# Stick-breaking attention: cumulative sums as two single-pass products, value products ahead of the log weights

## The edit

The running sums' operands are split into a high part (`sp_hi`, `later_hi`, copied to float32r by ScalarE) and a low part (`sp_lo`, `later_lo`, the difference, by VectorE), and the float32 product with each becomes two float32r products. The masks are copied once to float32r. TensorE does the value products of a turn ahead of its log weights instead of behind them, and GpSimd's two tasks change places in its loop. GpSimd's running sum now waits for the low part of the one before.

```diff
@@ TensorE @@
-                if b >= 0:
-                    pe.wait_ge(masked, masks_before[i + 1])
-                else:
-                    pe.wait_ge(sp_done, i + 1)
-                mm = pe.matmul(L[0:keys, 0:T - t0], neg_tri[0:keys, 0:keys], sp[i % NSP][0:keys, 0:T - t0],
-                               start=False, stop=True, skip_group_check=True)
+                pe.wait_ge(sp_lo_done, i + 1)
+                for half in (sp_hi[i % 2], sp_lo[i % 2]):
+                    mm = pe.matmul(L[0:keys, 0:T - t0], neg_tri_r[0:keys, 0:keys], half[0:keys, 0:T - t0],
+                                   start=False, stop=True, skip_group_check=True)
                 if b != 3:
                     t1 = P * (b + 1)
-                    pe.wait_ge(later_done, masks_before[i - 1])
-                    mm = pe.matmul(L[0:keys, t1 - t0:T - t0], neg_one[:, 0:keys], later[h % 2][:, t1:T],
-                                   start=False, stop=True, skip_group_check=True)
+                    pe.wait_ge(later_lo_done, masks_before[i - 1])
+                    for half in (later_hi[h % 2], later_lo[h % 2]):
+                        mm = pe.matmul(L[0:keys, t1 - t0:T - t0], neg_one_r[:, 0:keys], half[:, t1:T],
+                                       start=False, stop=True, skip_group_check=True)
                 mm.then_inc(logw_done, 1)
...
                 if s in unit_at:
                     project(unit_at[s])
+                if s >= 4:
+                    attend(s - 4)
+                    attend(s - 3)
                 if 2 <= s < NI + 2:
                     log_weights(s - 2)
                     log_weights(s - 1)
...
-                if s >= 4:
-                    attend(s - 4)
-                    attend(s - 3)
@@ ScalarE @@
                     act.activation(wT[i % NW][0:keys, 0:T - t0], banks[i % LB][0:keys, 0:T - t0], ACT.Exp).then_inc(w_done, 1)
+                    if b >= 0:
+                        act.wait_ge(later_done, masks_before[i + 1])
+                        act.activation(later_hi[h % 2][:, t0:T], later[h % 2][:, t0:T], ACT.Copy).then_inc(later_hi_done, 1)
...
                     act.activation(a, a, ACT.Ln, bias=1.0).then_inc(ln_done, 1)
+                if 1 <= s <= NI:
+                    i = s - 1
...
+                    if b >= 0:
+                        act.wait_ge(masked, masks_before[i + 1])
+                    else:
+                        act.wait_ge(sp_done, i + 1)
+                    if i >= 2:
+                        act.wait_ge(logw_done, i - 1)
+                    act.activation(sp_hi[i % 2][0:keys, 0:T - t0], sp[i % NSP][0:keys, 0:T - t0], ACT.Copy).then_inc(sp_hi_done, 1)
                 if s in split_at:
                     w_upper(split_at[s])
@@ VectorE @@
+            def sp_lower(i):
...
+                v.wait_ge(sp_hi_done, i + 1)
+                if i >= 2:
+                    v.wait_ge(logw_done, i - 1)
+                v.tensor_tensor(sp_lo[i % 2][0:keys, cols], sp[i % NSP][0:keys, cols], sp_hi[i % 2][0:keys, cols].bitcast(F32), ALU.subtract).then_inc(sp_lo_done, 1)
+
+            def later_lower(i):
...
+                v.wait_ge(later_hi_done, masks_before[i + 1])
+                v.tensor_tensor(later_lo[h % 2][:, cols], later[h % 2][:, cols], later_hi[h % 2][:, cols].bitcast(F32), ALU.subtract).then_inc(later_lo_done, 1)
+
+            for s in range(NI + 2):
+                if s >= 2:
+                    sp_lower(s - 2)
                 if s < NI:
...
                     v.tensor_scalar(za[s % NA][0:keys, 0:T - t0].bitcast(I32), banks[s % LB][0:keys, 0:T - t0].bitcast(I32),
                                     0x7FFFFFFF, None, ALU.bitwise_and).then_inc(abs_done, 1)
-                if s >= 1:
+                if s >= 3:
+                    later_lower(s - 3)
+                if 1 <= s <= NI:
                     i = s - 1
...
                     if i >= NSP:
-                        v.wait_ge(logw_done, i - NSP + 1)
                         v.wait_ge(later_done, masks_before[i - NSP + 1])
@@ GpSimd @@
-            for s in range(NI + 2):
+            for s in range(NI + 1):
+                if s >= 1:
+                    i = s - 1
+                    if att_items[i][1] >= 0:
+                        g.wait_ge(w_done, i + 1)
+                        w = wT[i % NW][:, 0:P]
+                        g.affine_select(out=w, in_=w, compare_op=ALU.is_gt, fill=0.0, base=0, pattern=[[1, P]], channel_multiplier=-1).then_inc(w_masked, 1)
...
                             if s >= 2:
-                                g.wait_ge(logw_done, s - 1)
+                                g.wait_ge(later_lo_done, masks_before[s - 1])
...
-                            g.wait_ge(logw_done, s + 1)
+                            g.wait_ge(later_lo_done, masks_before[s - 1])
```

More of the change, by code:

```diff
@@ L155, in build @@
         assert at <= ROWS_AT + D
+        halves = [nc.alloc_sbuf_tensor_at(f"half{i}", [P, T], F32R, offset=ring_at + 4 * (MIX + i * T)) for i in range(8)]
+        assert 8 * T <= KD * TM
+        sp_hi, sp_lo, later_hi, later_lo = halves[0:2], halves[2:4], halves[4:6], halves[6:8]
         sq = [[view(ring, ROWS_AT + D + c * T, T) for c in range(NC_)], [za[0], za[1], sp[0], sp[1]]]
@@ L180, in build @@
         wpart = [[view(parts, 2 * KD * TM + (2 * i + half) * 512, 512) for half in range(2)] for i in range(2)]
-        assert 2 * KD * TM + 2048 <= STAGES * 2 * FF + 4 * KD * SLOTS
+        neg_tri_r, neg_one_r = (view(parts, 2 * KD * TM + 2048 + i * P, P) for i in range(2))
+        assert 2 * KD * TM + 2048 + 2 * P <= STAGES * 2 * FF + 4 * KD * SLOTS
         vec_rows = view(ring, ROWS_AT + 3 * D, P, rows=32)
@@ L262, in build @@
         z_done, abs_done, exp_done, ln_done, sp_done, masked = (sem("z_done"), sem("abs_done"), sem("exp_done"), sem("ln_done"), sem("sp_done"), sem("masked"))
+        tri_ready, sp_hi_done, sp_lo_done, later_hi_done, later_lo_done = (
+            sem("tri_ready"), sem("sp_hi_done"), sem("sp_lo_done"), sem("later_hi_done"), sem("later_lo_done"))
         later_done, logw_done, w_done, w_masked, av_done, att_copied = (sem("later_done"), sem("logw_done"), sem("w_done"), sem("w_masked"), sem("av_done"), sem("att_copied"))
@@ L530, in _ @@
             pe.wait_ge(ones_ready, 1)
-            pe.wait_ge(masks_ready, 3)
+            pe.wait_ge(tri_ready, 2)
             def scores(s):
@@ L816, in _ @@
                     act.activation(a, a, ACT.Ln, bias=1.0).then_inc(ln_done, 1)
+                if 1 <= s <= NI:
+                    i = s - 1
+                    h, b = att_items[i]
+                    t0, keys = span(b)
+                    if b >= 0:
[5 more added lines that the diff above has]
+                    act.activation(sp_hi[i % 2][0:keys, 0:T - t0], sp[i % NSP][0:keys, 0:T - t0], ACT.Copy).then_inc(sp_hi_done, 1)
                 if s in split_at:
@@ L1063, in _ @@
             v.wait_ge(masks_ready, 3)
-            for s in range(NI + 1):
+            v.tensor_copy(neg_tri_r, neg_tri).then_inc(tri_ready, 1)
+            v.tensor_copy(neg_one_r, neg_one).then_inc(tri_ready, 1)
+            def sp_lower(i):
+                h, b = att_items[i]
+                t0, keys = span(b)
+                cols = slice(0, T - t0)
+                v.wait_ge(sp_hi_done, i + 1)
[3 more added lines that the diff above has]
+            def later_lower(i):
+                h, b = att_items[i]
+                if b < 0:
+                    return
+                cols = slice(P * b, T)
+                v.wait_ge(later_hi_done, masks_before[i + 1])
[3 more added lines that the diff above has]
+                    sp_lower(s - 2)
                 if s < NI:
```

## What the kernel has to compute

```python
z = jnp.einsum('bhqd,bhkd->bhqk', qb, kb).astype(jnp.float32) * scale
valid = (kpos < qpos) & (kpos >= pad)
log_keep = jnp.where(valid, -jax.nn.softplus(z), 0.0)
later = lax.cumsum(log_keep, axis=3, reverse=True) - log_keep
log_w = jax.nn.log_sigmoid(z) + later
w = jnp.where(valid, jnp.exp(log_w), 0.0)
outs.append(jnp.einsum('bhqk,bhkd->bhqd', w.astype(vb.dtype), vb))
```

## Baseline

| | |
|---|---|
| time, median of 3 runs | 1587.17 us (1586.11 to 1587.53) |
| span of the profiled execution | 1583.9 us |
| TensorE matmuls busy | 1491.8 us, 94% |
| VectorE busy | 1248.6 us, 79% |
| ScalarE busy | 1000.3 us, 63% |
| GpSimd busy | 229.6 us, 14% |
| 180 to 190 us: TensorE, VectorE, ScalarE, GpSimd busy | 8.74, 7.16, 5.10, 5.09 us |
| 240 to 250 us: TensorE, VectorE, ScalarE, GpSimd busy | 9.90, 3.18, 3.10, 0.65 us |

### Its profile

The page is one execution under the profiler, slowest core; times in us unless marked ns, Lnnn a source line. Parts: engine busy times, 40 slices in busy tenths (PEclk is TensorE's granted clock), DMA queues, the critical chain, the costliest instruction groups (busy, mean ns, idle before and its releaser), DMA issues.

```text
span 1583.9 us, 20745 instructions
## 1 busy us (share of the span) xinstructions
PE 1491.8 (94%) x6895; PEld 1033.9 (65%) x6895; DVE 1248.6 (79%) x1161; ACT 1000.3 (63%) x806; POOL 229.6 (14%) x232
## 2 busy tenths in 40 slices
PE   6999999995899999999999999999999999999992
PEld 5865654453577777777777777777777777777760
DVE  4343553218799999999999999999999999999977
ACT  4334344214577777777777777777777777777751
POOL 2002222000211111112111111111211111111200
PEclk9999999996899999999999999999999999999995
DMA  6201002516699999999999999999999999999917
GB/s 228 97 10 43 12 1 107 193 68 230 253 365 369 362 368 366 357 365 371 361 372 369 372 359 363 365 356 365 363 364 371 370 361 367 368 358 365 369 56 286
DMA packets 91080, 453.18 MB, mean 286 GB/s; under 512 B 11296, under 2 KB 11328, under 8 KB 57200
## 3 DMA queue, kind: packets, MB, share of 16 engines
q1 hardware_dynamic: 83552, 436.07, 72.8%
q0 software_dynamic: 7504, 16.79, 3.1%
HBM read 444.83 MB, written 17.56 MB: 292 GB/s over the span
## 4 chain that ended last, share of the span: by engine, by line
PE 78%; DVE 3%; ACT 1%; issue 0%; DMA 0%; POOL 0%; DVEq 0%; ACTq 0%; POOLq 0%
PE bank L658 67%; PE bank L621 3%; PE bank L652 3%; PE bank L671 2%; DVE res L1350 1%; DVE low L1272 1%; PE bank L742 1%; PE bank L610 0%; PE bank L525 0%; PE bank L646 0%; DMA misc<-ffn_rows,tok_idx 0%; PE bank L551 0%; DVE ring L1357 0%; ACT parts L877 0%; PE bank L600 0%
## 5 line engine op out<-in xcount | busy, mean ns | idle before, releaser
L658 PE MATMUL bank<-parts 128*96 128x512 f32 x3072 | 992.7, 398 | 8.2 <-DVE low L1272 6.1
L1272 DVE TENSOR_TENSOR low<-ring,parts 128x2048 fp32r<-128x2048 f32 x384 | 870.7, 2288 | 68.4 <-ACT parts L877 66.6
L877 ACT ACTIVATE parts<-ring 128x2048 fp32r<-128x2048 f32 x384 | 737.8, 1924 | 279.1 <-PE bank L658 279.1
L658 PEld LDWEIGHTS bank<-parts 128*96 128x96 f32 x3072 | 498.7, 162 | 219.7 <-DVE low L1272 9.0
L658 PE MATMUL bank<-low,parts 128*96 128x512 f32 x1536 | 608.1, 396 | 0.0
L658 PEld LDWEIGHTS bank<-low,parts 128*96 128x96 f32 x1536 | 249.9, 163 | 102.5 <-issue 0.5
L1447 POOL DMA_INDIRECT misc<-ffn_rows,tok_idx x32 | 80.1, 2504 | 961.4 <-DVE tok_idx L1208 961.4
L514 PE MATMUL bank<-parts 128*128 128x512 f32 (+4 forms) x888 | 152.8, 332 | 5.5 <-DVE parts L979 2.8
L514 PEld LDWEIGHTS bank<-parts 128*128 128x128 f32 (+1 forms) x888 | 130.3, 193 | 30.9 <-DVE parts L979 7.2
L979 DVE TENSOR_TENSOR parts<-ring,parts 128x512 fp32r<-128x512 f32 x40 | 29.5, 737 | 70.8 <-ACT parts L759 70.8
L881 ACT ACTIVATE parts<-bank 128x768 fp32r<-128x768 f32 x65 | 51.7, 795 | 29.5 <-PE bank L652 29.5
(11 more groups left out here) (197 smaller groups left out, 807.6 us busy)
## 6 DMA issues: line engine op xcount, KB each, us to landing
ring<-in_w_gu_dram SPq DMA_DIRECT2D x256, 1024.0 KB, 5.9
ring<-in_w_down_dram SPq DMA_DIRECT2D x128, 1024.0 KB, 5.6
ring<-in_w_in_dram SPq DMA_DIRECT2D x6, 2048.0 KB, 9.3
ring<-choice_rows SPq DMA_DIRECT2D x8, 1024.0 KB, 11.9
ring<-in_w_out_dram SPq DMA_DIRECT2D x1, 4096.0 KB, 12.8
res<-in_x_dram SPq DMA_DIRECT2D x4, 512.0 KB, 5.3
ffn_rows<-ring SPq DMA_DIRECT2D x4, 512.0 KB, 2.8
out_dram<-ring SPq DMA_DIRECT2D x4, 512.0 KB, 2.7
```

What stands on the lines that cost most here:

```text
L658: mm = pe.matmul(out_bank[0:SLOTS, :], lhs[:, x_half, k, :], w[:, q * 512:(q + 1) * 512], start=(start and n == 0), stop=(stop and n == 2))
L877: act.activation(stage[:, g % STAGES, :, :], src, ACT.Copy).then_inc(hi_done, step_of(it, g))
L1272: v.tensor_tensor(dst, src, stage[:, g % STAGES, :, :].bitcast(F32), ALU.subtract).then_inc(lo_done, step_of(it, g))
```

## Timing with the edit

New time over old: 1.0237, so slower.

The kernel after the change takes 1623.57 us (median of 4 runs, 1622.96 to 1625.74), the kernel before, run beside it, 1586.91 us (1586.11 to 1587.53). The ratio is 1.0237, with a 95% interval of 1.0224 to 1.025: 36.7 us slower, where 10 us faster was forecast.

What follows compares the result with a forecast made beforehand. The prediction took TensorE to bound the kernel in the attention: 22 us saved on the sums, less about 12 us of new waits, gives net 10 us and 1577 us, range 1568 to 1588 us.

Steps and rivals of the forecast that it cites:

- TensorE bounds the stage: In the attention, from 130 to 278 us, TensorE is busy nearly all the time and the chain of waits runs through its matmuls.
- The sums were to get 22 us cheaper: On TensorE, halving the passes of the running sums saves 40% of 55.8 us, 22 us.
- The added work: 72 copies on ScalarE, 34 us, and 72 subtractions on VectorE, 38 us; both engines have this room in total.
- The new waits: TensorE waits for a pair's second item's log weights, seven times at 3 us; with the last turns, about 12 us come back.
- The wait of 1.25 us: Before the change, TensorE already waited 1.25 us for VectorE at the place of the predicted new waits.
- The saving was to reach the end whole: TensorE's saving in the attention reaches the kernel's end whole, since the experts start only when the attention is through.
- the prediction's sentence on the other side: ScalarE and VectorE pace all twenty turns, 1.4 us wait each, 28 against 22 us, or clock falls: 1593 us; slower 0.14.
- The values moved ahead of the log weights: Scores, values moved ahead and the first sum give TensorE about 2.5 us of work while a pair's second item's log weights wait.

## Review

### Why the prediction was wrong

Forecast were 1577 us and a gain of 10 us; measured were 1623.57 us and a loss of 36.7 us. The main cause: the split put two subtractions for each item (one makes `sp_lo`, one `later_lo`) into VectorE's in-order list at places where they lengthened the chain from one item's log weights to those of later items, until TensorE waited for that chain. With nothing changed in the code but the places of these subtractions, the kernel took 1599.97 us, which is 23.6 of the 36.7 us less.

- That TensorE bounds the stage was right before the change and wrong after it. In the attention it was busy for 168.6 of 183 us, and then for 180.7 of 220 us. A bound that is read from the kernel before holds only as long as the other queues keep up. They had the room in total: VectorE was busy 127 and ScalarE 104 of those 220 us even after the change.
- The sums were to get 22 us cheaper by half the passes. The direction was right, the size was not. By the records nothing is halved: a float32 sum leaves two matmul records, and so do the high and the low product. They are shorter: for 512 columns the two of float32 took 0.96 us, those of the high and low part 0.57 us after the change at a granted clock of 1.00 (at 158.7 us). But summed over all sizes and at the clock granted the saving was 11.8 us, of 53.7 us.
- The added work was priced at 34 us on ScalarE and 38 us on VectorE. The 72 copies took 34.5 us, but the 72 subtractions took 49.0 us, since those that started beside an addition on GpSimd took about twice as long (the last part has the numbers).
- The new waits were put at about 12 us, all at one place: this is the step that failed most. The prediction followed the log weights of a pair's second item to its subtraction behind the weight split of a projection unit, and put 3 us on each of seven turns. (The wait of 1.25 us that it took for an earlier one at this place was another: a projection waited there for VectorE to read its bank.) The wait for the subtraction is real: the profile after has six with 16.2 us in all, five of them right behind a weight split, and with `sp_lo` made ahead of the split the kernel took 1613.8 us, 9.8 us less. What was overlooked is the other subtraction. `later_lo` of one item, which cannot be made before that item's exponential, since ScalarE's copy of `later` stands behind it, stood in VectorE's list ahead of the maximum of the item two further on, which needs nothing of it. So the exponential of one item held up the softplus, copy, log weights and exponential of another, and the scores waited for that last exponential as it frees their bank: 16.8 us in all, 1.7 us before. With `later_lo` alone put behind the maximum and the mask the kernel took 1606.5 us, 17.1 us less, with every instruction still there. With the sums over later blocks back in float32, and so without the 64 copies and subtractions of `later`, it took 1603.95 us. What these instructions cost beyond their place that run does not show, since its float32 sums cost TensorE time again (25.4 us against 17.1 us).
- The saving was to reach the end whole, but there was none to carry. The new waits start at the first scores, which wait 7.7 us, not 2.7 us, since the float32r masks are made behind VectorE's work on the expert biases. With both subtractions moved, making them early took off another 3.1 us (1599.97 to 1596.87 us), a difference within the spread of the runs.
- That the clock may fall in the gaps stood only in the prediction's sentence on the other side, which ended at 1593 us. It had the waits about right (28 us, where 24.9 us more idle time were measured), but set the full 22 us of saving against them and gave the clock no price. The longer chain through ScalarE and VectorE stood in the same sentence, as the strongest way to the other side; being slower was given a chance of 0.14. TensorE's untouched matmuls took 131.8 us before and 154.6 us after, 22.8 us more, at a mean granted clock of 0.82 and not 0.99. Behind one wait of 4.57 us the clock was 0.55 for 3 us, and it came back to 1.00 while TensorE worked without a break; in the 3 us behind the four other waits of 2.71 to 4.39 us it was 0.50 to 0.59. The Trainium skill's page "TensorE: Matmul & The Clock Gate", in "HAM oscillation — how this bites in real kernels", describes this for a kernel whose matmuls wait for transfers: the wait between two bursts of matmuls throttles the clock, and the next burst starts slow. The trace agrees, with waits for ScalarE and VectorE in the place of transfers. With both subtractions moved, the waits for the exponential and for `sp_lo` fell by 5.1 and 7.7 us and the untouched projections from 96.3 to 89.8 us.
- The values moved ahead of the log weights were to give TensorE something to do. They do, and it was worth nothing here. With the values back behind, the kernel took 1624.1 us, no change; the waits changed places: with the values behind, the scores wait 12.1 us and the sums 23.0 us, with them ahead 16.8 and 16.2 us.

The sum that the traces give for the attention is 12.1 us more busy and 24.9 us more idle, 37.0 us; measured were 36.7 us for the kernel. Counted by groups, whose overlap makes the sum differ by 1.1 us, the busy part is 22.8 us more for the untouched matmuls and 11.8 us less for the sums.

What stays open: even with both subtractions moved and the masks early the kernel is 10.6 us slower than before, so the split sums never paid here. That rest holds the wait for `sp_lo`, still 8.6 us, the scores' wait, still 10.6 us, and a clock that is still below full. No run separated the clock's fall from the waits, for instance by keeping the waits and giving the passes back; that it follows from the waits is read from the traces. GpSimd's new order was in every run and was not tried alone; in the trace after the change TensorE waits for GpSimd for 1.9 us, 5.6 us before.

### What to carry to other kernels

When work is moved from a bounding engine to two that have room, the totals say little. Write down, for each new instruction, what stands behind it in its engine's list and what it waits for itself: if it waits for a late stage of one item and stands ahead of an early stage of another, the stages are chained and the pipeline loses its depth. Put work that depends on late stages behind the early stages of the next items. Price every wait that way for all users of the result (here also the scores that wait for a bank), and add the clock that TensorE loses after each of the longer waits: here it was about as much as the waits themselves, 22.8 us on the matmuls that the change does not touch against 24.9 us more idle time.

### What the runs showed of the hardware

- VectorE's subtraction with two inputs in SBUF stretches when it starts beside an addition on GpSimd. By shape the groups after the change are (count, busy, mean ns):

```profile
L1102 DVE TENSOR_TENSOR half<-ring,half 128x512 fp32r<-128x512 f32 x8 | 8.2, 1030 | 6.3 <-ACT half L817 6.1
...
L1094 DVE TENSOR_TENSOR half<-ring,half 128x512 fp32r<-128x512 f32 x8 | 7.1, 885 | 2.1 <-ACT half L836 2.1
...
L1094 DVE TENSOR_TENSOR half<-ring,half 16x512 fp32r<-16x512 f32 x8 | 5.4, 675 | 2.1 <-ACT half L836 2.1
```

The same 512 columns take 675 ns for the items of 16 keys, which have no running sum of their own, and 885 and 1030 ns in the mean for the items that have one. The means hide two kinds. A subtraction of 512 columns with no addition beside it took 0.67 to 0.69 us; the five that started after a GpSimd addition had begun took 1.35 to 1.62 us, as this one beside an addition from 147.43 to 148.69 us:

```profile
147.43 1.26 POOL L1479 TENSOR_TENSOR ring<-ring 128x512 f32<-128x512 f32 x1
...
147.64 1.60 DVE L1102 TENSOR_TENSOR half<-ring,half 128x512 fp32r<-128x512 f32 x1 [1.95 <-ACT half L817]
```

Where the subtraction started first, by 0.2 us at 193.42 us, it took 0.78 us and the addition 1.70 us. The number of keys is not the reason: with only the sums inside a block split, a subtraction for 16 keys that met an addition took 1.57 us. The reads of PSUM on VectorE do not stretch (the magnitude of 512 columns takes 686 ns, a PSUM read beside an addition at 245.97 us 0.68 us). The Trainium skill's page "GPSIMD Engine Reference" says in "Specifications" that the SBUF interfaces are shared with VectorE and that VectorE's instructions with two SBUF inputs contend with GpSimd. The trace agrees, with 0.69 us alone and 1.60 us beside the addition. It made the chain's links longer, since the subtraction of `later` comes when GpSimd has just been released too.

- What the single-pass type saves, a fall of the clock can take back. The pair of products over 512 columns behind the 4.57 us of waiting took 1.22 us, more than the 0.96 us of a float32 sum at full clock. In the last sums of the attention, at a granted clock of 0.52 (306 to 310 us), the pairs follow one another 0.96 us apart.
